# Two weight tiles per pass at the start of six stages, and pooling matrices of the reached rows kept in h's second buffer

## What was changed

A function `first_pair` takes the first two jobs of the six stages together: for each tile of h, the six matmuls of the first weight tile and then the six of the second. In the up stages both modulation parts stand ahead of it. The box matrices hold, for each group and tile of 128 tokens, the rows of the grid that the window reaches, and stand as four tensors, three in the buffer of h_lo and one in that of g_hi; in the layer before the second pooling stage they and its weights are loaded at the beginning of the last two down segments.

```diff
+def box_columns():
+    columns, sizes = [], []
+    for g in range(len(POOL_WINDOWS)):
+        at, starts = 0, []
+        for i in range(POOL_TILES):
+            r0, r1 = rows_reached(g, i)
+            starts.append(at)
+            at += (r1 - r0) * GRID_W
+        columns.append(starts + [at])
+        sizes.append(at + N_PROMPT)
+    return columns, sizes
...
-        box = nc.alloc_sbuf_tensor_at("box", [P, 4, POOL_TILES + 1, N_SAMPLE], F32, offset=g_base)
+        box_at = [h_base + KT * unit + 4 * sum(BOX_SIZE[:g]) for g in range(3)] + [g_base + 2 * unit]
+        box = [nc.alloc_sbuf_tensor_at(f"box{g}", [P, BOX_SIZE[g]], F32, offset=box_at[g]) for g in range(4)]
...
+            def first_pair(n, outs, h_at):
+                for k in range(KT):
+                    pe.wait_ge(h_ready, h_at + k + 1)
+                    wk = slice(k * P, (k + 1) * P)
+                    for i, ps in enumerate(outs):
+                        j, r = (n + i) % SLOTS, TILE_OF_JOB[n + i] % RAW
+                        if k == 0:
+                            pe.wait_ge(lo_done, n + i + 1)
+                        for u, (w, h) in enumerate(((w_hi[j], h_hi), (w_hi[j], h_lo), (w_lo[r], h_hi))):
+                            for c0, c1 in HALVES:
+                                mm = nc.tensor.matmul(ps[:, c0:c1], w[:, wk], h[:, k, c0:c1], start=(k == 0 and u == 0),
+                                                      stop=(k == KT - 1 and u == 2), skip_group_check=True)
+                        if k == KT - 1:
+                            mm.then_inc(job_done, 1)
...
-                    job_steps(n0, 0, 5 * KT, 2, KT * split_norms[2 * layer])
+                    pe.wait_ge(job_used, n0)
+                    first_pair(n0, result[0:2], KT * split_norms[2 * layer])
+                    job_steps(n0, 2 * KT, 5 * KT, 2)
...
-                    project(0, 3 * KT, KT * split_norms[2 * layer])
+                    pe.wait_ge(job_used, n0)
+                    first_pair(n0, [result[diff_slot(0)], result[diff_slot(1)]], KT * split_norms[2 * layer])
+                    project(2 * KT, 3 * KT)
...
                     mod_part(n, m, before)
-                    if what == "up":
-                        job(n, KT, lambda k: h_hi[:, k, :], lambda k: h_lo[:, k, :],
-                            KT * split_norms[2 * layer + 1] if place == 0 else None)
-                    else:
+                    if place == 1:
+                        first_pair(n - 1, result[0:2], KT * split_norms[2 * layer + 1])
+                    elif what == "up" and place:
+                        job(n, KT, lambda k: h_hi[:, k, :], lambda k: h_lo[:, k, :])
+                    elif what == "down":
...
+                if KINDS[layer] == 0 and layer:
+                    what = what[1:]
                 for dst, src in what:
                     act.dma_start(dst[:], src).then_inc(mixer_landed, 16)
-                if KINDS[layer] == 0 and layer:
-                    act.dma_start(box[:], box_kept).then_inc(mixer_landed, 16)
+
+            def pool_constants(layer, n, groups):
+                act.wait_ge(job_done, n)
+                for g in groups:
+                    act.dma_start(box[g][:], box_kept[g]).then_inc(mixer_landed, 16)
+                if 3 in groups:
+                    act.dma_start(pool_w[:], dram["pool_w"][pools[layer]]).then_inc(mixer_landed, 16)
...
                     if n:
                         ahead(n)
+                    if layer + 1 in pools and what == "down" and index == 0 and p0 >= LOW_PAIRS:
+                        pool_constants(layer + 1, n, range(3) if p0 == LOW_PAIRS else [3])
```

More of the change, by code:

```diff
@@ L47 @@
 LAST_DOWN = SEGMENTS[-1][1]
+LOW_PAIRS = SEGMENTS[-2][1]
 LAST = [p0 + n - 1 for what, p0, n in SEGMENTS if what == "up" and p0 != 18]
@@ L77, in rows_reached @@
     return max(0, ROWS_OF_TILE * i - w + 1), min(ROWS, ROWS_OF_TILE * i + ROWS_OF_TILE + w)
+def box_columns():
[9 more added lines that the diff above has]
+    return columns, sizes
+BOX_AT, BOX_SIZE = box_columns()
+assert sum(BOX_SIZE[:3]) <= KT * T and BOX_SIZE[3] <= 6 * T and 4 * 2 * 256 <= 6 * T
 def ffn_jobs():
@@ L228, in trunk @@
         pool_h = nc.alloc_sbuf_tensor_at("pool_h", [P, KT, T], F32, offset=h_base)
-        box = nc.alloc_sbuf_tensor_at("box", [P, 4, POOL_TILES + 1, N_SAMPLE], F32, offset=g_base)
-        box_kept = nc.dram_tensor("box_kept", [P, 4, POOL_TILES + 1, N_SAMPLE], F32, kind="Internal").ap()
-        pool_w = nc.alloc_sbuf_tensor_at("pool_w", [P, 4 * 2 * 256], F32, offset=g_base + 4 * (POOL_TILES + 1) * N_SAMPLE * 4)
+        box_at = [h_base + KT * unit + 4 * sum(BOX_SIZE[:g]) for g in range(3)] + [g_base + 2 * unit]
+        box = [nc.alloc_sbuf_tensor_at(f"box{g}", [P, BOX_SIZE[g]], F32, offset=box_at[g]) for g in range(4)]
+        box_kept = [nc.dram_tensor(f"box_kept{g}", [P, BOX_SIZE[g]], F32, kind="Internal").ap() for g in range(4)]
+        pool_w = nc.alloc_sbuf_tensor_at("pool_w", [P, 4 * 2 * 256], F32, offset=g_base + 12 * unit)
         hg = Region("hgrn")
@@ L325, in trunk @@
         for layer in range(DEPTH):
-            at += 16 * (3 if KINDS[layer] == 0 and layer else (2, 2, 4)[KINDS[layer]])
+            at += 16 * (6 if KINDS[layer] == 0 and layer else (2, 2, 4)[KINDS[layer]])
             mixer_loads[layer] = at
@@ L438, in product, with job @@
                 return mm
-            def job(n, nk, hi, lo, h_at=None):
+            def job(n, nk, hi, lo):
                 j, r = n % SLOTS, TILE_OF_JOB[n] % RAW
@@ L447, in job @@
                 for k in range(nk):
-                    if h_at is not None:
-                        pe.wait_ge(h_ready, h_at + k + 1)
                     wk = slice(k * P, (k + 1) * P)
@@ L455, in job, with job_steps @@
                 mm.then_inc(job_done, 1)
-            def job_steps(n0, a, b, depth, h_at=None):
+            def first_pair(n, outs, h_at):
[12 more added lines that the diff above has]
+                            mm.then_inc(job_done, 1)
+            def job_steps(n0, a, b, depth):
                 for step in range(a, b):
@@ L464, in job_steps @@
                         pe.wait_ge(job_used, n + 1 - depth)
-                    if h_at is not None and step < KT:
-                        pe.wait_ge(h_ready, h_at + k + 1)
                     wk = slice(k * P, (k + 1) * P)
@@ L598, in mix @@
                             at = slice(r0 * GRID_W, r1 * GRID_W)
-                            nc.tensor.matmul(out[:, at], src[:, i * P:(i + 1) * P], box[:, g, i, at],
+                            b0 = BOX_AT[g][i]
+                            nc.tensor.matmul(out[:, at], src[:, i * P:(i + 1) * P], box[g][:, b0:b0 + (r1 - r0) * GRID_W],
                                              start=(i == 0), stop=(i == POOL_TILES - 1), skip_group_check=True)
-                        nc.tensor.matmul(out[:, N_SAMPLE:T], src[:, N_SAMPLE:T], box[:, g, POOL_TILES, 0:N_PROMPT],
+                        nc.tensor.matmul(out[:, N_SAMPLE:T], src[:, N_SAMPLE:T], box[g][:, BOX_AT[g][POOL_TILES]:BOX_SIZE[g]],
                                          start=True, stop=True).then_inc(pool_done, 1)
@@ L605, in _ @@
                     turn_in(0)
-                    pe.wait_ge(box_ready, 1)
+                    pe.wait_ge(box_ready, 4)
                     for o in range(KT):
@@ L722, in _, with project @@
                     sides = [0]
-                    def project(a, b, h_at=None):
+                    def project(a, b):
                         for step in range(a, b):
@@ L733, in project @@
                                     pe.wait_ge(job_used, n if i >= 6 else n - 1)
-                            if i == 0:
-                                pe.wait_ge(h_ready, h_at + k + 1)
                             wk = slice(k * P, (k + 1) * P)
@@ L1000, in _ @@
                         copy_batch(6)
-                        act.wait_ge(box_ready, 1)
-                        act.dma_start(box_kept, box[:]).then_inc(box_stored, 16)
+                        act.wait_ge(box_ready, 4)
+                        for g in range(4):
+                            act.dma_start(box_kept[g], box[g][:]).then_inc(box_stored, 16)
                     def copy_in(o):
@@ L1021, in _ @@
                         ahead(0)
-                        act.wait_ge(box_stored, 16)
+                        act.wait_ge(box_stored, 16 * 4)
                 if kind == 1:
@@ L1359, in build_box @@
                     means = inv[:, g * T:g * T + N_SAMPLE].rearrange("p (r c) -> p r c", c=GRID_W)
+                    at_p = slice(BOX_AT[g][POOL_TILES], BOX_SIZE[g])
                     for i in range(POOL_TILES):
+                        first_row, end_row = rows_reached(g, i)
+                        b0 = BOX_AT[g][i]
+                        tile = box[g][:, b0:b0 + (end_row - first_row) * GRID_W].rearrange("p (r c) -> p r c", c=GRID_W)
                         for half in range(ROWS_OF_TILE):
@@ L1364, in build_box @@
```

(9 more changed lines are left out.)

## The program it belongs to

```python
def pool_mixer(h, rows, cols, w_pool, scale):
    hg = h.reshape(bsz, rows, cols, len(POOL_WINDOWS), POOL_GROUP)   # windows 2, 4, 8, 16
    for g, w in enumerate(POOL_WINDOWS):
        xg = hg[..., g, :]
        outs.append(box_mean_1d(box_mean_1d(xg, w, 1), w, 2) - xg)
    y = jnp.einsum('brwgi,gio->brwgo', jnp.stack(outs, axis=3), w_pool)
    return y.reshape(bsz, n, D_MODEL) * scale

def conv_ffn(h, rows, cols, w_up, conv_w, conv_b, w_down):
    u = (h @ w_up).reshape(bsz, rows, cols, 2 * D_FF)
    u = depthwise_conv_3x3(u, conv_w) + conv_b
    a, v = jnp.split(u, 2, axis=-1)
    return (jax.nn.silu(a) * v).reshape(bsz, n, D_FF) @ w_down

def trunk_layer(x, cond, i, p, rows, cols, cache):
    h = rms_norm(x, p['norm1'][i]) * (1 + sc1) + sh1
    x = x + gt1 * mixer(h)                      # kind = i % 3
    h = rms_norm(x, p['norm2'][i]) * (1 + sc2) + sh2
    return x + gt2 * conv_ffn(h, ...)
```

## Baseline

| what | value |
|---|---|
| time, median of 3 (lowest to highest) | 3327.85 us (3324.61 to 3327.88) |
| the profiled execution, its span | 3326.99 us, 3325.2 us |
| TensorE busy | 3063.4 us, 92% |
| VectorE busy | 2121.1 us, 64% |
| ScalarE busy | 1026.0 us, 31% |
| GpSimd busy | 854.9 us, 26% |
| TensorE's waits for h_lo, lines 453, 739, 470 | 39.9, 12.9 and 11.9 us |
| TensorE's wait for the box matrix, line 437 | 17.2 us, once |
| box matrix | one store and one load of 5,120 KB |

### Its profile

One profiled execution on the slowest core, in us unless ns is written; L12 is line 12 of the kernel. 1 busy time (PEld: TensorE's weight loads), 2 busy tenths in 40 slices (PEclk: granted clock), 3 DMA queues, 4 the chain that ended last, 5 costly groups with the idle time before them and its releaser, 6 DMA issues.

```text
span 3325.2 us, 53017 instructions
## 1 busy us (share of the span) xinstructions
PE 3063.4 (92%) x22264; PEld 2919.5 (88%) x22264; DVE 2121.1 (64%) x3870; ACT 1026.0 (31%) x1655; POOL 854.9 (26%) x404
## 2 busy tenths in 40 slices
PE   5899999979999989999989888889999996999997
PEld 3699998979999979999988777779999995999997
DVE  5476384557777768548545666757737554784854
ACT  2333232232222233223222333433323223332322
POOL 0133223322222223232332111122322330333332
PEclk8999999989999999999999999999999998999999
DMA  8333334311111233333331111123333332122222
GB/s 333 136 137 127 140 138 143 103 60 55 56 56 50 81 111 132 135 128 122 116 108 53 42 37 42 51 95 137 127 139 128 115 108 89 67 77 77 77 94 78
DMA packets 98158, 340.81 MB, mean 102 GB/s; under 512 B 11520, under 2 KB 19968, under 8 KB 97152
## 3 DMA queue, kind: packets, MB, share of 16 engines
q1 hardware_dynamic: 87408, 316.07, 27.5%
q10 hardware_dynamic: 10512, 21.34, 1.8%
HBM read 327.40 MB, written 9.96 MB: 101 GB/s over the span
## 4 chain that ended last, share of the span: by engine, by line
PE 79%; DVE 15%; ACT 3%; issue 2%; DMA 1%; SPq 0%; ACTq 0%; DVEq 0%
PE acc L453 52%; PE acc L470 6%; PE acc L739 4%; PE acc L496 3%; PE acc L437 3%; PE acc L485 2%; PE acc L667 2%; DVE ffn_acc_v L1719 2%; PE acc L559 1%; DVE ffn_acc_a L1719 1%; DVE ffn_sq L1269 1%; DVE hgrn_qs L1489 1%; DVE h_lo L1293 1%; DVE ffn_rstd L1257 1%; DVE diff_prob L1637 1%
## 5 line engine op out<-in xcount | busy, mean ns | idle before, releaser
L429 POOL TENSOR_TENSOR w_lo<-w_raw,w_hi 128x1024 fp32r<-128x1024 f32 (+2 forms) x400 | 854.7, 2143 | 2440.5 <-ACT w_hi L902 2440.4
L453 PE MATMUL acc<-h_hi,w_hi 128*128 128x320 f32 x2816 | 662.2, 317 | 40.1 <-DVE h_lo L1293 39.9
L453 PE MATMUL acc<-h_hi,w_lo 128*128 128x320 f32 x2816 | 645.1, 310 | 0.0
L453 PE MATMUL acc<-h_lo,w_hi 128*128 128x320 f32 x2816 | 644.8, 310 | 0.0
L1719 DVE SCALAR_TENSOR_TENSOR ffn_acc_v<-acc,ffn_conv,ffn_acc_v 128x441 f32<-128x441 f32 (+3 forms) x880 | 542.2, 616 | 92.2 <-ACT ffn_acc_v L1207 92.2
L1719 DVE SCALAR_TENSOR_TENSOR ffn_acc_a<-acc,ffn_conv,ffn_acc_a 128x441 f32<-128x441 f32 (+3 forms) x880 | 543.4, 617 | 49.3 <-ACT ffn_acc_a L1207 40.2
L902 ACT ACTIVATE w_hi<-w_raw 128x1024 fp32r<-128x1024 f32 (+2 forms) x400 | 372.0, 934 | 542.5 <-DMA w_raw<-in_wall 247.1
L453 PEld LDWEIGHTS acc<-h_hi,w_hi 128*128 128x128 f32 x2816 | 467.9, 189 | 72.8 <-issue 52.4
L453 PEld LDWEIGHTS acc<-h_lo,w_hi 128*128 128x128 f32 x2816 | 474.3, 189 | 0.0
L453 PEld LDWEIGHTS acc<-h_hi,w_lo 128*128 128x128 f32 x2816 | 473.7, 189 | 0.0
L453 PE MATMUL acc<-g_hi,w_hi 128*128 128x320 f32 x1408 | 330.3, 316 | 25.2 <-DVE ffn_acc_a L1719 25.0
(11 more groups left out here) (235 smaller groups left out, 4175.5 us busy)
## 6 DMA issues: line engine op xcount, KB each, us to landing
w_raw<-in_wall SPq DMA_DIRECT2D x552, 512.0 KB, 3.5
w_start<-in_wall SPq DMA_DIRECT2D x40, 512.0 KB, 10.9
box_kept<-box ACTq DMA_DIRECT2D x1, 5120.0 KB, 21.2
box<-box_kept ACTq DMA_DIRECT2D x1, 5120.0 KB, 16.2
x<-in_x SPq DMA_DIRECT2D x1, 2560.0 KB, 11.1
out_y<-pool_h SPq DMA_DIRECT2D x8, 320.0 KB, 2.3
pool_w<-in_pool_w ACTq DMA_DIRECT2D x2, 1024.0 KB, 4.8
pool_inv<-in_inv ACTq DMA_DIRECT2D x1, 1280.0 KB, 6.0
```

The lines of the kernel that those rows point to most:

```text
L429: nc.gpsimd.tensor_tensor(w_lo[t % RAW][:, at], w_raw[t % RAW][:, at], w_hi[n % SLOTS][:, at].bitcast(F32), ALU.subtract).then_inc(lo_done, 1)
L453: mm = nc.tensor.matmul(result[j][:, c0:c1], w[:, wk], h[:, c0:c1], start=(k == 0 and u == 0), stop=(k == nk - 1 and u == 2), skip_group_c ...
```

## On the chip

The edit saved 1.2% of the run time.

| what | value |
|---|---|
| time after, median of 4 (lowest to highest) | 3285.22 us (3283.31 to 3289.9) |
| time before, measured with it, median of 4 | 3326.23 us |
| ratio, 95% interval | 0.9881, 0.9864 to 0.9898 |
| the profiled execution after, its span | 3289.9 us, 3288.1 us |

The kernel is 41 us faster, 1.2%. The profiled execution of after is the longest of its four, so the two traces show 37.1 us of the 41.

The account below looks back on a forecast made before the run. The prediction took TensorE to bound the kernel (92% busy), waiting for h at six stages and a transfer at the second pooling. Pairing 23 us plus pooling 8.5, layer 0 nothing, made 31.5: 3296 us, between 3288 and 3305.

Parts of the forecast that it names:

- The mechanism: Head of six stages: h tiles pace the first job; paired, about 1.8 us work per tile against roughly 2 between tiles.
- 14.3 of work: Layer 1's up stage: TensorE's estimated work on the paired jobs, 14.3 us of the 16.8 for the pair.
- the slow beginning: Layer 1's up stage: TensorE's first matmuls run slowly, estimated to add 2.5 us to the pair.
- the give-back: Six stages: copies out of PSUM start later, third job of HGRN and attention waits; 4 us counted per up stage, 3.5 others.
- two transfers fewer: Second pooling stage: two transfers fewer issued ahead of the square root, about 0.9 us gained.
- the chosen stage: Layer 1's up stage, where pairing was estimated at 16.8 us against 21.9, a gain of about 5.
- 23: Pairing at six stages: 4 us for each up stage and 3.5 for each of two others, 23 us.
- the early loads: Second pooling stage: matmuls start 7.7 us earlier with matrices already there; with fewer transfers 8.5 us, all on the path.

## Afterwards

### Why the time came out below the range

**The main cause.** The time fell from 3326 to 3285 us because two weight tiles are multiplied with each tile of h as it arrives at the head of six stages. With that pairing alone the kernel took 3292.0 us, a saving of 34.7 us (28.6 to 38.6); with the early, narrow pooling matrices alone it took 3319.8, a saving of 6.9 (4.3 to 10.6). The sum is 41.6, the change gave 41.0. About 0.6 us in each up stage is not the pairing itself but the modulation part between the first two jobs, which now runs in the wait for the first tile.

**The mechanism was right.** Before, the first job of a stage is paced by VectorE, and TensorE's second job can only follow. The tiles of h come 1.97 us apart: in layer 1's up stage a pass starts at 1212.57 behind a wait of 0.83 us, and the next one is

```profile
1214.54 0.56 PE L453 MATMUL acc<-h_hi,w_hi 128*128 128x320 f32 x2 [0.83 <-DVE h_lo L1293]
```

When TensorE was given filler matmuls ahead of the stage, so that its granted clock stood at 1.00 at the first tile, the kernel before did not get faster (3328.47 us, ratio 0.9995 to 1.0013), and from the fourth tile on TensorE still waited 0.84 us for most of them. Paired, a pass takes 1.76 us at the full clock, a little less than VectorE needs for a tile. But at half the clock, where the stage begins, the first pass takes 3.4 us; TensorE falls behind the tiles there and does not catch up with them, so no wait remains: 16.90 us from the first matmul to the end of the pair in layer 1, where the prediction estimated 16.8, as 14.3 of work and 2.5 for the slow beginning. Started at the full clock, behind tiles that lay ready, the same pair took 14.33 us, so both terms were right. The listed waits would have undersized the gain: those for h_lo fell from 64.7 to 46.2 us, by 18.5, where the six heads of stages, from VectorE's reciprocal of the norm to the third job, gained 33.9.

**The step that failed: the give-back.** The prediction gained 5 us at each stage and then took 1 us off for an up stage and 1.5 for HGRN and attention, 7 us of 30 in all, because both results come at once and ScalarE copies them out of PSUM late. They are late: apart from one short operation VectorE begins the first convolution 4.8 us behind the end of the pair. But nothing waits for it. The last operation on the first result, from VectorE's timeline of the kernel after, and then the modulation part ahead of the fifth job, which needs that PSUM slot, from the chain:

```profile
1224.01 0.68 DVE L1771 SCALAR_TENSOR_TENSOR ffn_acc_a<-acc,ffn_conv,ffn_acc_a 128x441 f32<-128x441 f32 x1
```

```profile
1225.64 0.12 PE acc L536 x2
1225.75 0.57 PE acc L529 x16
1226.33 1.81 PE acc L471 x11
```

The slot is free at 1224.69, and TensorE comes to it at 1225.64: four PSUM slots hold the delay. From the third job to the next reciprocal the up stages of layers 0, 1 and 3 take 519.2, 511.1 and 466.0 us before and 519.1, 509.5 and 466.0 after, so nothing was given back there. Layer 2's takes 510.2 and 510.4, although two transfers fewer save 1.0 us at its end. In HGRN and attention the third job starts 0.0 and 0.2 us behind the pair, and the rest of HGRN takes 489.6 us before and 490.1 after. In layer 2 and in HGRN the two timelines part among matmuls at half the clock that waited for nothing. Whether the attention stage returns something later stays open: from its third job on it takes 448.0 us before and 450.1 after, but 448.7 and 451.2 in two other kernels without pairing (the pooling matrices alone, and the kernel before with filler matmuls). Over the six whole stages 32.8 us were gained, 1.0 of them by the transfers: of the 33.9 at the heads about 2 us did not last, and none of them is traced to a late result.

**A smaller miss: the clock fell a second time.** The gain was sized on one stage and taken for all. In HGRN, in attention and in layer 3's up stage the granted clock of the kernel before falls again during the last passes of the first job, a cost that the chosen stage does not show. Stretches of TensorE before, in HGRN and layer 3 (us from the start, length, busy, instructions, granted clock, DMA share, GB/s), and then the like of after:

```profile
692.09:696.09 4.00, 2.33 (x13) 0.94 0.01 4
696.09:700.09 4.00, 4.00 (x20) 0.63 0.11 20
2835.94:2839.94 4.00, 4.00 (x19) 0.59 0.18 57
```

```profile
691.81:695.81 4.00, 3.99 (x28) 1.00 0.11 15
2805.51:2809.51 4.00, 4.00 (x29) 1.00 0.19 49
```

Ahead of the fall TensorE is busy for 2.33 of 4 us, in bursts between tiles; 0.63 and 0.59 are means of the full clock and of half of it. In HGRN, attention and layer 3's up stage the third job came 29.64, 28.81 and 29.69 us behind the reciprocal, and 28.4 us in each with the pooling matrices alone, where the clock did not fall there: 3.0 us in all. No paired stage of the kernel after or of the one with the pairing alone has such a fall, in twelve stages; one of the six in the kernel with the pooling matrices alone has, layer 1's up stage with 31.15. The Trainium skill, "TensorE: Matmul & The Clock Gate", section "HAM oscillation — how this bites in real kernels", tells of waits for transfers, longer than the matmuls between them, that send the clock down ahead of every burst. These rows go beyond that example: the waits were for VectorE, 0.83 us of the 1.97 between tiles, and the clock fell all the same. With 7 and 3.0 us, 10 of the 10.9 us between 23 and the 33.9 at the heads are accounted for; the 3.0 belong to the execution that was traced, since the place and number of these falls vary.

**The pooling was oversized.** The prediction gave 8.5 us to the early loads: 7.7 us of earlier start and 0.9 for two transfers fewer ahead of the square root. Both came: the pooling's first matmul stands 7.4 us behind the reciprocal, where it stood 15.0 before, and the time from the norm's last matmul to the reciprocal fell from 2.2 to 1.2 us. But the stretch got only 5.4 us shorter. ScalarE takes its work in the program's order, in which the first copy of a pooled tile stands behind all eight tiles of h. TensorE before, then TensorE and ScalarE in the kernel after:

```profile
2768.37 4.61 PE L437 MATMUL acc<-pool_w,pool_h 128*128 128x128 f32 x20 [17.19 <-DMA box<-box_kept]
2773.86 4.32 PE L437 MATMUL acc<-pool_w,pool_h 128*128 128x128 f32 x20 [0.89 <-ACT pool_mixed_in L1010]
```

```profile
2735.79 4.61 PE L457 MATMUL acc<-pool_w,pool_h 128*128 128x128 f32 x20 [8.66 <-ACT pool_h L1010]
2742.55 4.61 PE L457 MATMUL acc<-pool_w,pool_h 128*128 128x128 f32 x20 [2.16 <-ACT pool_mixed_in L1057]
```

```profile
2739.88 1.94 ACT L1010 ACTIVATE pool_h<-ffn_sq,mod 128x512 f32<-128x512 f32 x4 [0.15 <-DVE ffn_sq L1318]
2741.73 0.68 ACT L1057 ACTIVATE pool_mixed_in<-acc 128x640 f32<-128x640 f32 x1
```

The transfer used to hide this, since ScalarE was done with the tiles at 2766.84 and it landed at 2768.27. With that copy moved between the fourth and the fifth tile, the wait fell to 0.89 us, its size before the change; so 1.3 us of the 2.2 that were lost (7.6 of start, 5.4 at the end) come from ScalarE's order. The rest is not traced to one cause and is less than what the stretch varies by, with when the clock rises: 57.15, 56.06 and 54.41 us with the early matrices and 62.56, 60.43 and 59.77 with the wide ones, in three traces each. On ScalarE's order the Trainium skill, "TensorE: Matmul & The Clock Gate", section "Architectural detail: the array is 16× 32×32, not 1× 128×128", says that the queues of ScalarE and VectorE are strictly first in, first out; the copy that starts only behind the eighth tile agrees.

The misses on the pairing and on the pooling have opposite signs. Alone, the pairing saved 11.7 us more than counted (34.7 for 23) and the pooling 1.6 less (6.9 for 8.5), so that the time left the range by only 2.8 us.

### What to carry to other kernels

Where a consumer is paced by tiles that a norm delivers, give it about as much work for each tile as the producer takes to make one. Here 1.76 us of work for each 1.97 us took 33.9 us out of six heads, and with the waits went a pattern of bursts in which the clock fell again. Size such a gain from the times at which the next work starts, and not from the listed waits, which fell by 18.5 us. Take a cost off for late results only if a row shows who would wait for them: here the slot was free 1.0 us before it was needed, and the 1 to 1.5 us taken off at each of six stages were most of the miss. When a wait for a transfer is removed, read the order of the engines behind it, because one that was hidden by the transfer comes next.

### What the runs showed of the hardware that was not expected

The 40 matmuls of 128 columns on plain f32 operands are 80 records and took 9.20 us at a granted clock of 1.00 (1182.70 to 1191.60, layer 1's up stage of the changed kernel), 0.23 us for each matmul; two matmuls of 320 columns on the rounded operands take 0.29 us from start to start at that clock. That is why the filler ran over the 6.9 us that it was to fill.
